# Last norm of a two-layer decoder trunk: first token tile by ScalarE, VectorE and GpSimd in blocks, second tile's first block shifted by VectorE

## The chip, the core and the metric

One core of one Trainium2 chip. The metric is the device time of one execution in microseconds (us). Five engines take part: TensorE (PE; its weight loads are PEld), VectorE (DVE), ScalarE (ACT), GpSimd (POOL) and SyncE (SP), which here only issues transfers. Each runs its own queue in order; they wait for one another with semaphores.

## What is computed

Two layers over 256 tokens of width 2048, all in f32: first latent attention, then a chunked delta rule, each beside a cross-attention into 256 memory tokens, each followed by a squared-ReLU MLP. After every half layer stands the same norm, and the last operation of the whole program is such a norm over the MLP's output:

```
def layer_norm(x, g, b):
    mu = jnp.mean(xf, -1, keepdims=True)
    var = jnp.mean(jnp.square(xf - mu), -1, keepdims=True)
    return ((xf - mu) * lax.rsqrt(var + LN_EPS) * g + b).astype(x.dtype)
...
    for i in range(DEPTH):
        ...
        x = layer_norm(ALPHA * x + y, ln1_g[i], ln1_b[i])
        ff = jnp.square(jax.nn.relu(x @ mlp_w1[i])) @ mlp_w2[i]
        x = layer_norm(ALPHA * x + ff, ln2_g[i], ln2_b[i])
    return x
```

## The kernel before

The 256 tokens are two token tiles of 128 (`TT` = 2, index `t`), one token per partition. The residual stream lies in `b.z` (128 x 2 x 2048, f32), cut into column blocks of `CN` = 512 (index `j`, four per tile); with two tiles that makes eight blocks to normalize and store at the end. Weights stream from HBM in chunks of 128 x 1024 (`raw`), which ScalarE (line 1290) and VectorE (line 1718) split in a high and a low part for three-pass products on TensorE.

In the last MLP group the last weight panel is ordered by halves of its columns (`final_panel`, from line 982): first 256 columns for both tiles, then the other 256 columns for tile 0, which raises `half_rows`, then those for tile 1. So tile 0 is complete some 6 us before tile 1. Behind it TensorE runs `final_shift` (line 1007): it puts the offsets b in four PSUM banks by a product with the identity (line 1011) and, when VectorE has built a diagonal matrix of -mean*rs for tile 1 (`diag`, line 1970), adds diag times the gains g (line 1014). Each product of 128 x 512 in f32 shows as two passes in the trace. So the bank j holds b - mean*rs*g.

VectorE works in `final_rows` (line 1921). `rows` adds a half panel's product to z and takes its statistics; `sums(t)` does it for a tile's last half, joins the statistics (line 1934), adds epsilon (line 1935) and raises `ln_mv`, and multiplies z by the gains (`gained`, line 1919; earlier columns were multiplied beside the last two panels by `mlp_group`). GpSimd raises the variance to the power -1/2 (`norm_rsqrt`, line 2473), and raises `ln_rs`. `factor_of_mean` (line 1940) then writes nmr = -mean*rs. For tile 0 VectorE builds the shift g*nmr + b of a block itself (`shift`, line 1945), then z*rs + shift (`scaled`, line 1950); blocks 0 and 1 before the sums of tile 1, blocks 2 and 3 after them, with the second rs and `diag` between those two. For tile 1 the shift comes from TensorE's bank, block by block (`fin_a`). Each finished block raises `fin`; SyncE waits for the blocks in the order of tile and block and stores each with one transfer of 128 x 512 (line 590, 256 KB). ScalarE and GpSimd do nothing else behind the last panel.

In the earlier norms (lines 1446 to 1454) ScalarE normalizes blocks as z*rs + nmr in one activation. `link` makes VectorE or GpSimd wait for its own operation before the next.

## Time and profile before

| what | value |
| --- | --- |
| median of 3 runs | 2344.99 us (2344.9 to 2345.16) |
| the profiled execution | 2345.13 us |
| its span, first to last instruction | 2343.4 us |
| TensorE busy | 2324.4 us, 99% |
| VectorE, ScalarE, GpSimd busy | 1425.5, 1058.5, 248.4 us |
| moved by transfers | 417.25 MB, mean 178 GB/s |

Times in the profile are in us from the span's start. Busy time is the engine's own; a mean over the whole span says little of the last ten microseconds, so these are read instruction by instruction.

### The profile page before, as it was taken

What the parts mean: (1) busy time and instruction counts of PE and PEld (TensorE: products, weight loads), DVE (VectorE), ACT (ScalarE), POOL (GpSimd) and SP (SyncE); (2) the same over time, 40 slices, a digit from 0 to 9 for tenths busy, and PEclk for the clock granted to TensorE, in tenths of its full rate; (3) what the DMA queues carried; (4) which work ended last, traced back from release to release, by engine and by line L of the source; (5) the groups of instructions that cost most, each with busy time, mean ns of one, the idle gap of its engine ahead of it and who ended that gap; (6) DMA issues with size and microseconds to landing.
All of it is one profiled execution on the core that took longest, in us unless ns stands there. A gap on an engine that the chain in (4) does not pass through costs nothing.

```text
span 2343.4 us, 37281 instructions
## 1 busy us (share of the span) xinstructions
PE 2324.4 (99%) x14601; PEld 2022.0 (86%) x14607; DVE 1425.5 (61%) x1544; ACT 1058.5 (45%) x1363; POOL 248.4 (11%) x254
## 2 busy tenths in 40 slices
PE   9999999999999999999999999999999999999999
PEld 8898888888888888888989899888888888888887
DVE  6654567555555555668666767566755555555557
ACT  4455454434434434435545445445443443443442
POOL 0052001000000000000032322200100100000000
PEclk9999999999999999999999999999999999999999
DMA  6663466666666566565544435354666566666664
GB/s 237 197 169 120 141 210 198 196 192 187 195 192 189 189 193 188 192 208 161 163 119 145 128 116 162 109 190 144 200 198 194 181 199 191 184 197 228 186 196 137
DMA packets 236683, 417.25 MB, mean 178 GB/s; under 512 B 23761, under 2 KB 46570, under 8 KB 234986
## 3 DMA queue, kind: packets, MB, share of 16 engines
q1 hardware_dynamic: 235162, 410.73, 56.5%
q10 hardware_dynamic: 1360, 4.19, 0.5%
q8 instruction: 123, 2.02, 0.4%
q14 instruction: 38, 0.31, 0.0%
HBM read 412.77 MB, written 2.10 MB: 177 GB/s over the span
## 4 chain that ended last, share of the span: by engine, by line
PE 95%; DVE 1%; DMA 1%; issue 1%; ACT 1%; POOL 0%; SPq 0%; POOLq 0%; DVEq 0%; ACTq 0%
PE quad L646 20%; PE quad L671 14%; PE quad L672 13%; PE quad L673 13%; PE quad L649 10%; PE quad L617 5%; PE quad L619 5%; PE quad L621 5%; DMA raw<-in_mem_w_kv 1%; PE quad L1139 1%; PE quad L724 1%; PE quad L822 1%; PE quad L894 1%; PE quad L896 1%; PE quad L895 1%
## 5 line engine op out<-in xcount | busy, mean ns | idle before, releaser
L1718 DVE TENSOR_TENSOR wlo<-raw,whi 128x1024 fp32r<-128x1024 f32 x760 | 983.2, 1301 | 700.9 <-ACT whi L1290 697.8
L1290 ACT ACTIVATE whi<-raw 128x1024 fp32r<-128x1024 f32 x760 | 800.8, 1058 | 887.2 <-PE quad L673 467.1
L646 PE MATMUL quad<-xs,whi 128*128 128x512 f32 x2048 | 646.2, 396 | 3.3 <-issue 1.7
L671 PE MATMUL quad<-whi,hh 128*128 128x512 f32 x1248 | 488.8, 392 | 1.0 <-POOL hl L2398 1.0
L673 PE MATMUL quad<-whi,hl 128*128 128x512 f32 x1248 | 485.9, 389 | 0.0
L672 PE MATMUL quad<-wlo,hh 128*128 128x512 f32 x1248 | 485.6, 389 | 0.0
L649 PEld LDWEIGHTS quad<-xs,wlo 128*128 128x128 f32 x2048 | 384.7, 188 | 90.4
L649 PE MATMUL quad<-xs,wlo 128*128 128x256 f32 x2048 | 402.4, 278 | 0.0
L646 PEld LDWEIGHTS quad<-xs,whi 128*128 128x128 f32 x2048 | 312.8, 189 | 4.7 <-issue 4.5
L671 PEld LDWEIGHTS quad<-whi,hh 128*128 128x128 f32 x1248 | 234.3, 188 | 50.1 <-POOL hl L2398 1.4
L673 PEld LDWEIGHTS quad<-whi,hl 128*128 128x128 f32 x1248 | 234.2, 188 | 49.0
L672 PEld LDWEIGHTS quad<-wlo,hh 128*128 128x128 f32 x1248 | 234.3, 188 | 48.0
L2479 POOL TENSOR_TENSOR hl<-relu,hh 128x1024 fp32r<-128x1024 f32 x32 | 81.6, 2551 | 1185.9 <-ACT hh L1500 1185.9
L617 PE MATMUL quad<-xs,whi 128*128 128x256 f32 x704 | 201.6, 286 | 0.0
L619 PE MATMUL quad<-xs,whi 128*128 128x256 f32 x704 | 199.1, 283 | 0.0
L621 PE MATMUL quad<-xs,wlo 128*128 128x256 f32 x704 | 199.1, 283 | 0.0
L617 PEld LDWEIGHTS quad<-xs,whi 128*128 128x128 f32 x704 | 134.9, 192 | 0.9 <-issue 0.5
L619 PEld LDWEIGHTS quad<-xs,whi 128*128 128x128 f32 x704 | 135.0, 192 | 0.0
L621 PEld LDWEIGHTS quad<-xs,wlo 128*128 128x128 f32 x704 | 135.0, 192 | 0.0
L2086 DVE TENSOR_TENSOR relu<-quad,low 128x1024 f32<-128x1024 f32 x32 | 39.2, 1225 | 47.8 <-ACT low L1496 47.8
L671 PE MATMUL quad<-whi,xs 128*128 128x512 f32 x160 | 64.2, 401 | 0.0
L673 PE MATMUL quad<-whi,xs 128*128 128x512 f32 x160 | 62.4, 390 | 0.0
(326 smaller groups left out, 2135.8 us busy)
## 6 DMA issues: line engine op xcount, KB each, us to landing
raw<-in_mlp_w SPq DMA_DIRECT2D x512, 512.0 KB
raw<-in_gdn_w_in SPq DMA_DIRECT2D x105, 512.0 KB
raw<-in_w_out SPq DMA_DIRECT2D x64, 512.0 KB
raw<-in_mem_w_kv SPq DMA_DIRECT2D x32, 512.0 KB
raw<-in_mla_w_in SPq DMA_DIRECT2D x25, 512.0 KB
raw<-in_mla_w_ukv SPq DMA_DIRECT2D x24, 256.0 KB
gb<-in_ln_g SPq DMA_DIRECT2D x4, 1024.0 KB, 7.7
gb<-in_ln_b SPq DMA_DIRECT2D x4, 1024.0 KB, 9.9
```

The costliest lines, as they stand in the source:

```text
L617: nc.tensor.matmul(o, b.whi[:, slot, k, cols], ah[:, kt, :], start=start, stop=False, skip_group_check=True)
L619: nc.tensor.matmul(o, b.whi[:, slot, k, cols], al[:, kt, :], start=False, stop=False, skip_group_check=True)
L621: last = nc.tensor.matmul(o, b.wlo[:, slot, k, cols], ah[:, kt, :], start=False, stop=stop, skip_group_check=True)
L646: last = nc.tensor.matmul(both, b.whi[:, slot, k, cols], b.xs[:, :, kt, :], start=start, stop=stop, skip_group_check=True)
L649: last = nc.tensor.matmul(ps[:, j, S:2 * S], b.wlo[:, slot, k, cols], b.xh[:, kt, :], start=False, stop=False, skip_group_check=True)
L671: nc.tensor.matmul(ps[:, t, 0:n], ah[:, kt, toks], hi[:, k, 0:n], start=start, stop=False)
L672: nc.tensor.matmul(ps[:, t, 0:n], ah[:, kt, toks], lo[:, k, 0:n], start=False, stop=False)
L673: last = nc.tensor.matmul(ps[:, t, 0:n], al[:, kt, toks], hi[:, k, 0:n], start=False, stop=stop)
L1290: nc.scalar.activation(b.whi[:, c % NSPLIT], b.raw[:, slot], ACT.Copy).then_inc(sem.hi_ready, 1)
L1718: nc.vector.tensor_tensor(b.wlo[:, c % NSPLIT], b.raw[:, c % NRAW], b.whi[:, c % NSPLIT].bitcast(F32), ALU.subtract).then_inc(sem.lo_ready, 1)
L2086: nc.vector.tensor_tensor(s_.rearrange("p (k s) -> p k s", s=S), quad_ps[(PANEL_AT[name] + u) % 2][:, :, 0:S], b.low[:, :, :], ALU.add).th ...
L2479: nc.gpsimd.tensor_tensor(b.hl[:, 4 * u:4 * u + 4, :].rearrange("p k s -> p (k s)"), b.relu[:, u % 2, :], b.hh[:, 4 * u:4 * u + 4, :].rear ...
```

## The change

`sums(0)` no longer multiplies by the gains, nor do the earlier steps for tile 0 (three of the six early multiplications, and one half block, go). When nmr of tile 0 is written, which now raises `ln_nmr`, ScalarE normalizes tile 0 in place, block by block in the order 0, 2, 1, 3, raising `ln_n`. VectorE then multiplies blocks 0 and 1 by g and adds b (`normed`), before the sums of tile 1; GpSimd does the same for blocks 2 and 3 (`last_block`): block 2 between the two rsqrt steps, block 3 behind the second. For tile 1 VectorE builds `diag` straight after the mean factor, then shifts and scales block 0 itself; TensorE's `final_shift` does blocks 1 to 3 alone. SyncE's waits follow: blocks 2 and 3 of tile 0 on the new semaphore `fin_pool`, the others on `fin`.

```diff
@@ -108,6 +108,8 @@
 
 OUT1_ORDER = [(0, 0), (0, 1), (0, 2), (0, 3), (1, 0), (0, 4), (1, 1), (0, 5), (1, 2), (1, 3), (0, 6), (0, 7),
               (1, 4), (1, 5), (1, 6), (1, 7)]
+NORM_ORDER = [0, 2, 1, 3]
+POOL_BLOCKS = [2, 3]
 OUT1_AHEAD = 1
 OUT1_BESIDE = [1, 1, 1, 1, 2, 2, 1]
 OUT1_EARLY = OUT1_AHEAD + sum(OUT1_BESIDE)
@@ -339,6 +341,7 @@
         self.hid_hi = signal("hid_hi")
         self.hid_lo = signal("hid_lo")
         self.fin = signal("fin")
+        self.fin_pool = signal("fin_pool")
         self.diag_set = signal("diag_set")
         self.fin_a = signal("fin_a")
         self.c_sum = signal("c_sum")
@@ -585,7 +588,10 @@
             mlp(1, "mlp1")
             for t in range(TT):
                 for j in range(4):
-                    sp.wait_ge(sem.fin, 4 * t + j + 1)
+                    if t == 0 and j in POOL_BLOCKS:
+                        sp.wait_ge(sem.fin_pool, POOL_BLOCKS.index(j) + 1)
+                    else:
+                        sp.wait_ge(sem.fin, 2 * t + j + 1)
                     c = slice(j * CN, (j + 1) * CN)
                     sp.dma_start(out[0, t * P:(t + 1) * P, c], b.z[:, t, c]).then_inc(sem.out_done, 16)
             sp.wait_ge(sem.out_done, 16 * 8)
@@ -1007,10 +1013,10 @@
             def final_shift():
 
                 pe.wait_ge(sem.gb_in, 32 * 4)
-                for j in range(4):
+                for j in range(1, 4):
                     nc.tensor.matmul(shift_banks[j], b.ident[:, :], b.gb[:, 1, j * CN:(j + 1) * CN], start=True, stop=False)
                 pe.wait_ge(sem.diag_set, 1)
-                for j in range(4):
+                for j in range(1, 4):
                     nc.tensor.matmul(shift_banks[j], b.diag[:, :], b.gb[:, 0, j * CN:(j + 1) * CN], start=False,
                                      stop=True).then_inc(sem.fin_a, 1)
 
@@ -1700,6 +1706,11 @@
             feed(UP * PANEL - OUT1_EARLY)
             norm(2, "ln1_1", CHUNK_AT["mlp1"])
             mlp(1, "mlp1", True)
+            act.wait_ge(sem.ln_nmr, 3 + 1)
+            for j in NORM_ORDER:
+                c = slice(j * CN, (j + 1) * CN)
+                nc.scalar.activation(b.z[:, 0, c], b.z[:, 0, c], ACT.Identity, bias=b.nmr[:, 0:1],
+                                     scale=b.rs[:, 0:1]).then_inc(sem.ln_n, 1)
 
 
         @block.vector
@@ -1922,6 +1933,7 @@
 
 
                 cols = [slice((UP - 1) * CN + i * S, (UP - 1) * CN + (i + 1) * S) for i in range(2)]
+                blocks = [slice(j * CN, (j + 1) * CN) for j in range(4)]
                 last_c = g * GCH + CHUNK_AT[name] + (u + 1) * PANEL
 
                 def rows(i, t):
@@ -1933,45 +1945,52 @@
                     link(rows(1, t))
                     link(nc.vector.bn_aggr(b.mv[:, t, :], b.stats[:, t, :, :].rearrange("p a c -> p (a c)")))
                     nc.vector.tensor_scalar(b.rs[:, t:t + 1], b.mv[:, t, 1:2], LN_EPS, None, ALU.add).then_inc(sem.ln_mv, 1)
-                    gained(t, cols[1])
+                    if t:
+                        gained(t, cols[1])
 
                 def factor_of_mean(t):
                     dve.wait_ge(sem.ln_rs, TT * 3 + t + 1)
-                    link(nc.vector.scalar_tensor_tensor(out=b.nmr[:, t:t + 1], in0=b.mv[:, t, 0:1], scalar=-1.0,
-                                                        in1=b.rs[:, t:t + 1], op0=ALU.mult, op1=ALU.mult))
+                    ins = nc.vector.scalar_tensor_tensor(out=b.nmr[:, t:t + 1], in0=b.mv[:, t, 0:1], scalar=-1.0,
+                                                         in1=b.rs[:, t:t + 1], op0=ALU.mult, op1=ALU.mult)
+                    if t:
+                        link(ins)
+                    else:
+                        ins.then_inc(sem.ln_nmr, 1)
+
+                def normed(j):
+                    zc = b.z[:, 0, blocks[j]]
+                    dve.wait_ge(sem.ln_n, 6 * 3 + NORM_ORDER.index(j) + 1)
+                    link(nc.vector.tensor_tensor(zc, zc, b.gb[:, 0, blocks[j]], ALU.mult))
+                    nc.vector.tensor_tensor(zc, zc, b.gb[:, 1, blocks[j]], ALU.add).then_inc(sem.fin, 1)
 
                 def shift(j):
-                    c = slice(j * CN, (j + 1) * CN)
-                    link(nc.vector.scalar_tensor_tensor(out=b.shift[:, j % 2, 0:CN], in0=b.gb[:, 0, c],
-                                                        scalar=b.nmr[:, 0:1], in1=b.gb[:, 1, c], op0=ALU.mult, op1=ALU.add))
-
-                def scaled(t, j, add_):
-                    c = slice(j * CN, (j + 1) * CN)
-                    nc.vector.scalar_tensor_tensor(out=b.z[:, t, c], in0=b.z[:, t, c], scalar=b.rs[:, t:t + 1], in1=add_,
+                    link(nc.vector.scalar_tensor_tensor(out=b.shift[:, 0, 0:CN], in0=b.gb[:, 0, blocks[j]],
+                                                        scalar=b.nmr[:, 1:2], in1=b.gb[:, 1, blocks[j]], op0=ALU.mult, op1=ALU.add))
+
+                def scaled(j, add_):
+                    zc = b.z[:, 1, blocks[j]]
+                    nc.vector.scalar_tensor_tensor(out=zc, in0=zc, scalar=b.rs[:, 1:2], in1=add_,
                                                    op0=ALU.mult, op1=ALU.add).then_inc(sem.fin, 1)
 
                 dve.wait_ge(sem.chunk_used, last_c - HALF)
                 for t in range(TT):
                     link(rows(0, t))
-                    gained(t, cols[0])
+                gained(1, cols[0])
                 dve.wait_ge(sem.half_rows, halves)
                 sums(0)
                 factor_of_mean(0)
-                for j in range(2):
-                    shift(j)
-                    scaled(0, j, b.shift[:, j % 2, 0:CN])
+                normed(0)
+                normed(1)
                 dve.wait_ge(sem.chunk_used, last_c)
                 sums(1)
-                for j in range(2, 4):
-                    shift(j)
-                    scaled(0, j, b.shift[:, j % 2, 0:CN])
-                    if j == 2:
-                        factor_of_mean(1)
-                        nc.vector.tensor_scalar(b.diag[:, :], b.ident[:, :], b.nmr[:, 1:2], None,
-                                                ALU.mult).then_inc(sem.diag_set, 1)
-                for j in range(4):
-                    dve.wait_ge(sem.fin_a, j + 1)
-                    scaled(1, j, shift_banks[j])
+                factor_of_mean(1)
+                nc.vector.tensor_scalar(b.diag[:, :], b.ident[:, :], b.nmr[:, 1:2], None,
+                                        ALU.mult).then_inc(sem.diag_set, 1)
+                shift(0)
+                scaled(0, b.shift[:, 0, 0:CN])
+                for j in range(1, 4):
+                    dve.wait_ge(sem.fin_a, j)
+                    scaled(j, shift_banks[j])
 
             def norm_factors(n):
 
@@ -2071,11 +2090,11 @@
                         if after_split is not None and u == 2 * UP - 1:
                             after_split(j)
                         k = (u - 2 * UP + 2) * 2 * TT + j
-                        if last_group and u >= 2 * UP - 2 and j < 2 * TT and k < (UP - 1) * TT:
+                        if last_group and u >= 2 * UP - 2 and j < 2 * TT and k < (UP - 1) * TT and k % TT:
 
                             dve.wait_ge(sem.gb_in, 32 * 4)
                             dve.wait_ge(sem.lo_ready, off + (c0 + NSPLIT + u * PANEL + j + 1))
-                            gained(k % TT, panel_cols(k // TT))
+                            gained(1, panel_cols(k // TT))
                     m = UP * GROUPS * l + u
                     if u < UP:
 
@@ -2467,8 +2486,8 @@
                 link(nc.gpsimd.tensor_copy(b.tric[r, :], b.tri[r, r]))
             nc.gpsimd.tensor_scalar(b.negtric[:, :], b.tric[:, :], -NEG, NEG, ALU.mult, ALU.add).then_inc(sem.masks_set, 1)
 
-            def norm_rsqrt(n):
-                for t in range(TT):
+            def norm_rsqrt(n, tiles=range(TT)):
+                for t in tiles:
                     pool.wait_ge(sem.ln_mv, TT * n + t + 1)
                     nc.gpsimd.tensor_tensor(b.rs[:, t:t + 1], b.rs[:, t:t + 1], b.mhalf[:, 0:1], ALU.pow).then_inc(sem.ln_rs, 1)
 
@@ -2542,7 +2561,18 @@
                 gdn(g)
             norm_rsqrt(2)
             mlp(1)
-            norm_rsqrt(3)
+            def last_block(i):
+
+                c = slice(POOL_BLOCKS[i] * CN, (POOL_BLOCKS[i] + 1) * CN)
+                pool.wait_ge(sem.ln_n, 6 * 3 + NORM_ORDER.index(POOL_BLOCKS[i]) + 1)
+                pool.wait_ge(sem.gb_in, 32 * 4)
+                link(nc.gpsimd.tensor_tensor(b.z[:, 0, c], b.z[:, 0, c], b.gb[:, 0, c], ALU.mult))
+                nc.gpsimd.tensor_tensor(b.z[:, 0, c], b.z[:, 0, c], b.gb[:, 1, c], ALU.add).then_inc(sem.fin_pool, 1)
+
+            norm_rsqrt(3, [0])
+            last_block(0)
+            norm_rsqrt(3, [1])
+            last_block(1)
 
 
 _INS = ["x", "mem", "positions", "mla_w_in", "mla_q_norm", "mla_w_uq", "mla_kv_norm", "mla_w_ukv", "gdn_w_in",
```

## Rows read from the trace of the kernel before

**Rows 1.** The page, part 4: the chain that ended last, shares by engine.

```profile
PE 95%; DVE 1%; DMA 1%; issue 1%; ACT 1%; POOL 0%; SPq 0%; POOLq 0%; DVEq 0%; ACTq 0%
```

**Rows 2.** That chain in order of time, its end: start us, us, what.

```profile
2335.62 0.30 DVE diag L1970
...
2335.97 3.71 PE quad L1014 x8
...
2339.71 0.75 DVE z L1950
```

**Rows 3.** Timeline of VectorE: start us, us, line, operation, out<-in, shapes, [idle before <-releaser].

```profile
2328.74 0.16 DVE L1940 SCALAR_TENSOR_TENSOR nmr<-mv,rs 128x1 f32<-128x1 f32 x1 [0.43 <-POOL rs L2473]
...
2332.34 0.42 DVE L1929 TENSOR_TENSOR z<-quad,z 128x256 f32<-128x256 f32 x1 [0.41 <-PE quad L992]
...
2333.58 0.15 DVE L1935 TENSOR_SCALAR rs<-mv 128x1 f32<-128x1 f32 x1
...
2338.85 0.75 DVE L1950 SCALAR_TENSOR_TENSOR z<-z,rs,quad 128x512 f32<-128x512 f32 x1
```

**Rows 4.** Timeline of GpSimd, same stretch.

```profile
2333.82 0.66 POOL L2473 TENSOR_TENSOR rs<-rs,mhalf 128x1 f32<-128x1 f32 x1 [5.11 <-DVE rs L1935]
```

**Rows 5.** Groups by line, 2318 to 2344: shapes xcount | busy us, mean ns | idle.

```profile
L1950 DVE SCALAR_TENSOR_TENSOR z<-z,rs,quad 128x512 f32<-128x512 f32 x4 | 3.0, 747 | 0.2
...
L1919 DVE TENSOR_TENSOR z<-z,gb 128x512 f32<-128x512 f32 x1 | 0.7, 694 | 0.1
```

**Rows 6.** View of the tile out: its stores' issues and landings.

```profile
L590 SPq DMA_DIRECT2D out<-z x8: 332/332/365, 2330.5 to 2340.5; - x8
...
DMA to landing us min/median/max: 2.3/2.5/2.9
```

**Rows 7.** Windows: length, each engine's busy us, last PEclk, DMA share, GB/s.

```profile
2336.50:2337.00 0.50, 0.50 (x3) 0.26 (x2) 0.47 (x2) 0.00 (x0) 0.00 (x0) 1.00 1.03 401
2338.25:2342.25 4.00, 1.42 (x4) 0.35 (x2) 1.98 (x3) 0.00 (x0) 0.00 (x0) 1.00 0.97 321
```

**Rows 8.** Timelines of VectorE and ScalarE in the third norm.

```profile
1618.15 0.15 DVE L1978 SCALAR_TENSOR_TENSOR nmr<-mv,rs 128x2 f32<-128x2 f32 x1
...
1618.34 1.52 ACT L1453 ACTIVATE z<-z,nmr,rs 128x512 f32<-128x512 f32 x2 [2.40 <-DVE nmr L1978]
```

**Rows 9.** Views of single lines: duration ns min/median/max, first and last start, shapes.

```profile
L1453 ACT ACTIVATE z<-z,nmr,rs x18: 798/802/815, 331.6 to 1629.7; 128x512 f32<-128x512 f32 x18
...
L2398 POOL TENSOR_TENSOR hl<-xf,hh x6: 1287/1292/1795, 1273.2 to 1536.1; 128x512 fp32r<-128x512 f32 x6
...
L1847 DVE TENSOR_SCALAR prob<-prob,rinv x40: 345/353/1349, 153.6 to 1540.0; 128x256 f32<-128x256 f32 x40
```

**Rows 10.** Timelines of VectorE and GpSimd where both work, three places.

```profile
1534.35 3.06 POOL L2398 TENSOR_TENSOR hl<-xf,hh 128x512 fp32r<-128x512 f32 x2 [15.58 <-ACT hh L1311]
1536.21 1.35 DVE L1847 TENSOR_SCALAR prob<-prob,rinv 128x256 f32<-128x256 f32 x1
...
1652.04 1.22 DVE L2003 TENSOR_TENSOR z<-z,gb 128x1024 f32<-128x1024 f32 x1
1652.17 3.36 POOL L2479 TENSOR_TENSOR hl<-relu,hh 128x1024 fp32r<-128x1024 f32 x1 [34.71 <-ACT hh L1500]
1653.18 3.44 DVE L1718 TENSOR_TENSOR wlo<-raw,whi 128x1024 fp32r<-128x1024 f32 x1
...
2248.74 2.43 POOL L2479 TENSOR_TENSOR hl<-relu,hh 128x1024 fp32r<-128x1024 f32 x1 [19.86 <-ACT hh L1500]
2249.64 2.61 DVE L1718 TENSOR_TENSOR wlo<-raw,whi 128x1024 fp32r<-128x1024 f32 x1 [0.94 <-ACT whi L1290]
```

**Rows 11.** Timeline of TensorE behind the last panel.

```profile
2332.14 3.60 PE L1011 MATMUL quad<-gb,ident 128*128 128x512 f32 x8
```

**Rows 12.** Windows behind TensorE's last pass, columns as in the windows above.

```profile
2339.80:2342.70 2.90, 0.00 (x0) 0.00 (x0) 0.65 (x1) 0.00 (x0) 0.00 (x0) 1.00 0.81 254
2342.90:2343.40 0.50, 0.00 (x0) 0.00 (x0) 0.00 (x0) 0.00 (x0) 0.00 (x0) 0.50 0.00 0
```

## The prediction

> **What bounds the kernel now.** The page first: the chain that ended last is TensorE for 95% of the span [rows 1]. No matrix product changes before the last panel ends, so the change can only act behind it. The chain in order of time [rows 2] shows where: when TensorE's last panel has ended, VectorE carries the end alone (the second token tile's sums from 2332.34 [rows 3], then blocks of the first tile), at 2335.62 it builds diag(-mean*rs), TensorE runs eight passes from 2335.97, and VectorE's last block starts at 2339.71. Below, times are us after 2300, so this is 32.34, 35.62, 35.97, 39.71. Behind the last block come its store and the end of the span at 43.4. So the 11.1 us from 32.34 to 43.4 are all there is to gain in.
>
> Inside it, two readings. VectorE works without a gap from the sums to diag [rows 2, 3], although rs of the second tile was ready at 34.48 (33.82+0.66 [rows 4]): diag waits behind shift and scale of the first tile's block 2. And the last block is held by TensorE: two passes take 0.86 us (3.74 less 2.88), VectorE's own block 0.75 [rows 5], and the third and fourth block start 2.88 and 3.74 us after TensorE's first pass [rows 2, 3]. The eight stores then follow: the last is issued at 40.5 and one takes 2.3 to 2.9 us to land [rows 6]; from 38.25 to 42.25 the transfer engines are full at 321 GB/s [rows 7], which is 0.81 us for each 0.262 MB store.
>
> **The change part by part.** *Removed.* On VectorE four shifts and four scalings of tile 0 (a scaling takes 0.75 us [rows 5], a shift is of the same form and size), and the gains on tile 0: three early ones of 512 columns and two of 256. The early ones lie in VectorE's slack beside TensorE and are worth nothing; if that cover were gone they would cost 0.7 us each. On TensorE two of eight passes of both kinds: the last block then starts 2.88 us after the first diag pass instead of 3.74, a gain of 0.86.
>
> *ScalarE's four normalizations* are the form of ScalarE's rows in the earlier norms: one takes 0.80 us, a pair 1.52, so 0.72 each in a row, starting 0.04 after the mean factor is written [rows 8, 9]. The factor of tile 0 ends at 28.90 [rows 3]: block 0 is ready at 29.74, block 2 at 30.46, block 1 at 31.18, block 3 at 31.90. ScalarE has nothing else to do here, and the same function ran on it without a table load; cost nothing beyond this latency.
>
> *The multiply and add per block.* On VectorE 0.69 us each [rows 5]; on GpSimd 512 columns with two inputs take 1.29 to 1.30 us when nothing is in the way [rows 9]. Four of each are wanted: two blocks per engine. If they ran side by side, VectorE would be through at 32.4 and GpSimd with block 2 at 33.2, before it is needed for the second rs at 33.8. They do not run side by side in this trace. At 1652.04 VectorE's multiply by gb (the very operation and tiles of the new step) ran 1.22 us, to 1653.26; GpSimd's operation started at 1652.17 took 3.36 instead of 2.43 and ended 1655.53, that is 2.27 after VectorE released it; VectorE's next, started 1653.18, took 3.44 instead of 1.22 and ended 1.09 after GpSimd. At 2249.64 VectorE took 2.61 beside a GpSimd operation that ended 2251.17, and even a one-input tensor_scalar, started 1536.21 beside a GpSimd pair that ended at 1537.41, took 1.35 instead of 0.35 [rows 9, 10]. So one waits for the whole of the other, and the waiter then needs its time less about 0.15 us: 0.55 for VectorE, 1.15 for GpSimd at 512 columns.
>
> The Trainium skill states this as a rule (SBUF — State Buffer, section "SBUF: two separate sides"): VectorE operations with two SBUF inputs or in a 2-port mode and GpSimd operations take one shared port pair as a lock, and whoever starts second waits out the whole instruction. The trace agrees, with the 2.61 and 3.36 us above. The rule speaks against this change, whose new work on both engines is of that kind.
>
> First tile, with that exclusion: VectorE multiplies block 0 from 29.77 to 30.46 and adds from 30.50 to 31.19. GpSimd wants block 2 at 30.54, runs to 32.34. VectorE's multiply of block 1 (ready 31.2) ends 32.89; GpSimd's add, wanted at 32.42, ends 34.04; VectorE's add ends 34.59. The other order at 30.5 gives 34.8. VectorE's queue is in order, so the second tile's sums, ready at 32.34, stand behind that add and start at 34.52: **+2.18**. This is the wait that takes the place of the removed shifts.
>
> Second tile: from the sums' start to the end of the variance row is 1.39 us (32.34 to 33.73 [rows 3]), then 0.09 to GpSimd and 0.66 for the power [rows 4]: rs at 36.65. Without new trouble the factor would be written by 36.83 and diag built at 36.87, against 35.62 before: the 0.93 won by not standing behind block 2 is inside the 2.18 already, net +1.25. From diag TensorE starts in 0.35 and the last block ends 2.88+0.75 later: 40.85, +0.39 against 40.46.
>
> But GpSimd's queue now holds block 3 right behind the power. If its multiply starts first (36.65 to 37.9), the factor ends at 38.0, GpSimd's add takes 38.0 to 39.2, diag is done at 39.35, TensorE starts at 39.4, the last block ends 39.4+2.88+0.75 = 43.03: +2.57. If the factor slips in first, the multiply holds diag until 38.13 and the add holds the new shift of block 0 until 39.25; shift, scale and three blocks at 0.71 to 0.75 end at 42.6 to 42.75: +2.2. No row here tells which of the two starts first, as they are released within 0.03 us; I take the middle, **+2.4**.
>
> *Stores.* SP now waits in the order of the blocks on two counters; block 3 of tile 0 (39.2 to 39.3) stands ahead of tile 1's, whose first is ready at 40.7, so nothing is held. The last five are 0.7 us or more apart, the last lands 2.5 us after issue as before: 0. Bounds: -0.2 (the 2.3 of a free queue) to +0.4 (the 2.9).
>
> *The sum.* The profiled run took 2345.13 us with a span of 2343.4, so 1.7 lie around the span, and stay. 2345.13 + 2.4 = 2347.5; the median of the runs is 0.14 below this run, so **2347.4**. Bounds of this case: 2346.9 (+2.1 with the short landing) to 2348.4 (+2.6, GpSimd's f32 output 0.1 dearer in four operations, long landing).
>
> **The rivals.** *A. They do run side by side; the change does what it says.* For it: nothing in the rows but that these tiles are 512 columns, not 1024. Then rs is at 34.48, diag from 34.69, TensorE from 35.04, last block 37.92 to 38.67, 1.8 earlier. But GpSimd ends block 3 only at 37.15, and four stores stand behind it in SP's order: first landing 39.5, four more at 0.65 (0.262 MB at the 401 GB/s of a lone store [rows 7]) to 0.81 each, last at 42.1 to 42.7 against 40.5+2.5 = 43.0. The stores become the bound: 2344.1 to 2344.7, say 2344.5.
>
> *B. Exclusion in the first tile alone*, VectorE's short steps of the second slipping ahead of GpSimd, or one of them held once (diag to 38.13, last block 41.82 by TensorE): +0.4 to +1.4, 2345.4 to 2346.4. Against it: GpSimd has no other work between the power and block 3.
>
> *C. Slower by more: TensorE's clock falls.* TensorE ends the b passes at about 34.9 (six instead of eight passes in 3.60 us from 32.14 [rows 11]) and stands until diag, at 38.1 to 39.4. At the end of this trace it stood from 39.68; the granted clock was still 1.00 (2.4 GHz) until 42.7 and 0.50 (1.2 GHz) after that [rows 12]. So a wait beyond some 3.0 us can meet the slow level, and this one is 3.2 to 4.5. Six passes at half rate cost up to 2.6 more: the last block starts 5.46 after TensorE, and ends at 44.4 or 45.6, +3.9 to +5.2: 2348.9 to 2350.2. It decides when diag comes later than about 37.9 and the fall lands in that gap; the one fall seen is no proof of where it would land. The Trainium skill (TensorE: Matmul & The Clock Gate, "HAM oscillation — how this bites in real kernels") states that waits in which TensorE stands bring it back to the slow level; the end of this trace agrees.
>
> **How the numbers follow.** Forecast 0.50, A 0.17, B 0.13, C 0.15, something unseen 0.05. The range takes the forecast with its bounds, A and B: 2344.1 to 2348.4, leaving C and the unseen out (0.20). A difference of 0.2%, 4.7 us, is about what a measurement of this kernel tells from no change. Forecast, A, B and half of C lie within it: 0.92. Slower by more: half of C, 0.07. Faster by more would need 4.7 of the last 11.1 us, which no case gives: 0.01.
>
> **What would show it.** Right: VectorE's and GpSimd's new multiplies and adds on tile 0 take 1.1 to 1.9 us instead of 0.69 and 1.29; the sums of tile 1 start near 34.5 after the last panel's end at 32.3; the gap from the power to diag is over 1 us; the last block ends near 43. A: all at their free times, and a queue of stores behind block 3. B: diag within 0.3 us of the power, or one wait there of 1.2. C: a granted clock of 0.5 under the diag passes, and passes of twice their spacing. The prediction is wrong at its root if the two engines' operations overlap in full.

## The result and the profile after

The changed kernel takes 2348.44 us (median of 22 runs, 2347.33 to 2351.13), the kernel before 2344.81 in the same comparison: 3.63 us more, ratio 1.0017 with a 95% interval of 1.0012 to 1.0023. The forecast was 2347.4 with a range up to 2348.4. The sign and most of the mechanism came as foretold; the size did not, and the reason is a term that the prediction had put among its rivals.

Executions differ by some microseconds in the 2300 us ahead of the last panel (in the profiled run of the changed kernel VectorE starts tile 0's last sums at 2325.51, in that of before at 2326.58). So what follows is measured within each profile, from the start of tile 0's last sums (the first row of `sums(0)`, which waits for TensorE) to the end of the span; call it the tail. Before: 2343.4 - 2326.58 = 16.82. After: 2346.2 - 2325.51 = 20.7, which is 3.9 more. The last panel's end is 5.7 us behind the start of the tail in both. The rows where the tail starts, before and after, and VectorE's last blocks before (they end 13.88 us into the tail) and after (17.99):

```profile
2326.58 0.42 DVE L1929 TENSOR_TENSOR z<-quad,z 128x256 f32<-128x256 f32 x1 [0.87 <-PE quad L992]
...
2337.28 3.18 DVE L1950 SCALAR_TENSOR_TENSOR z<-z,rs,quad 128x512 f32<-128x512 f32 x4
```

```profile
2325.51 0.42 DVE L1941 TENSOR_TENSOR z<-quad,z 128x256 f32<-128x256 f32 x1 [1.20 <-PE quad L998]
...
2341.89 1.61 DVE L1972 SCALAR_TENSOR_TENSOR z<-z,rs,quad 128x512 f32<-128x512 f32 x2 [0.92 <-PE quad L1020]
```

VectorE in the changed kernel, timeline of the tail (start us, us, line, operation, out<-in):

```profile
2328.61 0.69 DVE L1963 TENSOR_TENSOR z<-z,gb 128x512 f32<-128x512 f32 x1 [0.88 <-ACT z L1712]
2329.34 0.69 DVE L1964 TENSOR_TENSOR z<-z,gb 128x512 f32<-128x512 f32 x1
2330.02 1.73 DVE L1963 TENSOR_TENSOR z<-z,gb 128x512 f32<-128x512 f32 x1
2331.78 1.64 DVE L1964 TENSOR_TENSOR z<-z,gb 128x512 f32<-128x512 f32 x1
2333.34 0.41 DVE L1941 TENSOR_TENSOR z<-quad,z 128x256 f32<-128x256 f32 x1
...
2335.50 1.21 DVE L1953 SCALAR_TENSOR_TENSOR nmr<-mv,rs 128x1 f32<-128x1 f32 x1 [0.43 <-POOL rs L2492]
2336.74 1.37 DVE L1987 TENSOR_SCALAR diag<-ident,nmr 128x128 f32<-128x128 f32 x1
```

GpSimd, the same stretch:

```profile
2329.36 1.84 POOL L2569 TENSOR_TENSOR z<-z,gb 128x512 f32<-128x512 f32 x1 [1.83 <-ACT z L1712]
2331.28 1.59 POOL L2570 TENSOR_TENSOR z<-z,gb 128x512 f32<-128x512 f32 x1
2334.81 0.66 POOL L2492 TENSOR_TENSOR rs<-rs,mhalf 128x1 f32<-128x1 f32 x1 [1.94 <-DVE rs L1947]
2335.44 1.26 POOL L2569 TENSOR_TENSOR z<-z,gb 128x512 f32<-128x512 f32 x1
2336.77 1.26 POOL L2570 TENSOR_TENSOR z<-z,gb 128x512 f32<-128x512 f32 x1
```

Read the two side by side. GpSimd's multiply of block 2, started 0.02 us behind VectorE's add, takes 1.84 instead of 1.29 [rows 9]; then VectorE's multiply takes 1.73 instead of 0.69, GpSimd's add 1.59, VectorE's add 1.64. The sums of tile 1 start at 2333.34, 7.83 us into the tail; before it was 2332.34 - 2326.58 = 5.76 [rows 3]. Behind the power, GpSimd's multiply of block 3 comes first: the mean factor, 0.16 us of work, takes 1.21, and `diag` 1.37 instead of 0.30 [rows 2].

TensorE behind that (timeline), then windows of it (us, busy of PE, PEld, DVE, ACT, POOL, then the granted clock, transfer share, GB/s):

```profile
2338.17 4.54 PE L1020 MATMUL quad<-gb,diag 128*128 128x512 f32 x6 [4.36 <-DVE diag L1987]
```

```profile
2338.00:2338.50 0.50, 0.33 (x1) 0.33 (x2) 0.50 (x2) 0.00 (x0) 0.04 (x1) 0.76 0.00 0
2338.50:2341.50 3.00, 3.00 (x4) 1.13 (x4) 1.78 (x3) 0.00 (x0) 0.00 (x0) 0.50 0.45 175
2341.50:2342.00 0.50, 0.50 (x2) 0.19 (x1) 0.11 (x1) 0.00 (x0) 0.00 (x0) 0.82 0.30 119
2342.00:2343.00 1.00, 0.71 (x2) 0.00 (x0) 0.89 (x2) 0.00 (x0) 0.00 (x0) 1.00 0.53 203
```

TensorE stood for 4.36 us, and the granted clock fell to 0.50 (1.2 GHz) just as the six diag passes began; it was back at 1.00 for the last of them. They take 4.54 us.

### The profile page after: what moved, and what is told of

The parts are those of the page before. It is cut to its first block, busy times and chain, and to the rows that moved or that the text cites. A ratio compares the mean times of both kernels' runs of the same rounds, so it can differ in the third digit from the quotient of the medians.

```text
span 2346.2 us, 37272 instructions
## 1 busy us (share of the span) xinstructions
PE 2325.4 (99%) x14597; PEld 2023.2 (86%) x14603; DVE 1427.4 (61%) x1536; ACT 1061.2 (45%) x1367; POOL 253.2 (11%) x258
## 4 chain that ended last, share of the span: by engine, by line
PE 65%; issue 30%; POOL 2%; DVE 1%; DMA 1%; ACT 1%; SPq 0%; ACTq 0%; POOLq 0%; DVEq 0%
PE quad L652 10%; PE quad L677 9%; PE quad L679 9%; PE quad L678 9%; PE quad L655 5%; PE quad L623 5%; PE quad L625 5%; PE quad L627 5%; POOL hl L2498 1%; DMA raw<-in_mem_w_kv 1%; PE quad L1145 1%; PE quad L828 1%; PE quad L902 1%; PE quad L900 1%; PE quad L901 1%
```

## The experiments

Two theories. **T**: VectorE's and GpSimd's operations on two SBUF tiles exclude each other, in a first meeting ahead of the sums (2.07 us) and a second ahead of `diag` (2.1 us), and the wait that this makes for TensorE lets its clock fall as a second, smaller part. Rivals: **C alone**, the clock is the loss; **V**, the detour over ScalarE makes tile 0 late, whatever GpSimd does. All experiments are edits of the changed kernel. Times are medians; the kernel before, run beside them, had 2344.45 in the first two sets and 2344.59 in the third.

| run | median us | tail us (its start and the span's end, less 2300) | sums of tile 1 in the tail, later than before by | nmr, diag us | six diag passes us |
| --- | --- | --- | --- | --- | --- |
| before | 2344.81 | 16.82 (26.58, 43.4) | - | 0.15, 0.30 | (eight) 3.70 |
| changed | 2348.44 | 20.7 (25.51, 46.2) | +2.07 | 1.21, 1.37 | 4.54 |
| e1 no work on the blocks | 2342.80 | 15.0 (29.64, 44.6) | +0.09 | 0.16, 0.28 | 2.84 |
| e2 filled gap | 2346.87 | 19.1 (26.05, 45.2) | +2.08 | 1.21, 1.37 | 2.84 |
| e3 block 3 after diag | 2347.44 | 20.0 (26.88, 46.9) | +2.07 | 0.16, 0.28 | 4.43 |
| e4 VectorE alone | 2345.52 | 17.6 (26.26, 43.9) | +0.09 | 0.16, 0.29 | 2.84 |
| e5 both blocks after diag | 2345.85 | 17.9 (27.16, 45.1) | +0.08 | 0.16, 0.29 | 2.84 |
| e6 one block, apart | 2344.55 | 16.85 (27.25, 44.1) | 0.00 | 0.16, 0.29 | 2.84 |
| e7 GpSimd only writes | 2343.47 | 15.9 (25.79, 41.7) | +0.09 | 0.16, 0.75 | 2.84 |
| e8 changed, again | 2348.64 | 20.7 (27.08, 47.8) | +2.06 | 1.21, 1.37 | 4.52 |
| e9 block 2 alone, filled | 2344.11 | 16.9 (26.59, 43.5) | +2.07 | 0.16, 0.29 | 2.84 |
| e10 block 3 alone, filled | 2345.21 | 17.15 (25.65, 42.8) | +0.09 | 1.21, 1.37 | 2.84 |
| e11 PSUM blocks | 2344.03 | 16.5 (25.60, 42.1) | +0.01 | 0.16, 0.29 | (four, one each) 1.46 |

The tail and the rows are exact to some 0.05 us; a median of ten runs is not (ratios have intervals of about +-0.1%, 2 us), so the reading goes by the rows, and the medians are a check on it.

**e1, GpSimd's work on the blocks left out.**

```diff
-                link(nc.gpsimd.tensor_tensor(b.z[:, 0, c], b.z[:, 0, c], b.gb[:, 0, c], ALU.mult))
-                nc.gpsimd.tensor_tensor(b.z[:, 0, c], b.z[:, 0, c], b.gb[:, 1, c], ALU.add).then_inc(sem.fin_pool, 1)
+                nc.gpsimd.engine_nop().then_inc(sem.fin_pool, 1)
```

> GpSimd's four multiplies and adds on blocks 2 and 3 of tile 0 are left out (these blocks stay without gain and offset); its waits and its signals to the stores stay. T (VectorE and GpSimd exclude each other): the second tile's sums start within 0.1 us of the end of the last panel instead of 2.1 after it, the mean factor takes 0.15 us instead of 1.21, diag 0.29 instead of 1.37, TensorE's gap before diag is under 1 us and its clock stays at 1.00; the last block ends 1.8 us earlier than in the kernel before, counted from the panel's end; about 2343 us. V (the detour over ScalarE is what is late): the sums still start 1 us or more after the panel's end, about 2345.5. C alone (TensorE's clock is the whole loss): the time falls only by what the clock gives back, about 2346.8, and the VectorE rows stay long.

Measured 2342.80 us and a tail of 15.0. VectorE, timeline of e1:

```profile
2334.88 0.69 DVE L1964 TENSOR_TENSOR z<-z,gb 128x512 f32<-128x512 f32 x1
2335.49 0.42 DVE L1941 TENSOR_TENSOR z<-quad,z 128x256 f32<-128x256 f32 x1
...
2337.65 0.16 DVE L1953 SCALAR_TENSOR_TENSOR nmr<-mv,rs 128x1 f32<-128x1 f32 x1 [0.43 <-POOL rs L2492]
2337.85 0.28 DVE L1987 TENSOR_SCALAR diag<-ident,nmr 128x128 f32<-128x128 f32 x1
```

Every long row is back at its free length with ScalarE's part unchanged, and the tail is 1.8 shorter than before. V falls: the detour leaves the sums 0.09 us late. The 1.8 us is what the change would bring if blocks 2 and 3 cost nothing.

**e2, TensorE's gap filled.**

```diff
+                for _ in range(4):
+                    nc.tensor.matmul(shift_banks[0], b.ident[:, :], b.gb[:, 1, 0:CN], start=True, stop=True)
                 pe.wait_ge(sem.diag_set, 1)
```

> The changed kernel with four more products of identity and offsets (eight passes, 3.4 us) into a PSUM bank that nobody reads, in TensorE's gap before diag. T with the clock as a second, smaller part: the granted clock is 1.00 under the six diag passes, which take 2.6 us instead of 4.5; VectorE's and GpSimd's waits stay as they are (sums 2.1 us late, factor 1.2, diag 1.4); 1.0 to 1.7 us less than the changed kernel, about 2347.2, with a smaller spread between runs. C alone: back to about 2345.

TensorE and VectorE, timelines of e2:

```profile
2334.19 3.60 PE L1019 MATMUL quad<-gb,ident 128*128 128x512 f32 x8
2338.71 2.84 PE L1022 MATMUL quad<-gb,diag 128*128 128x512 f32 x6 [0.92 <-DVE diag L1989]
```

```profile
2336.04 1.21 DVE L1955 SCALAR_TENSOR_TENSOR nmr<-mv,rs 128x1 f32<-128x1 f32 x1 [0.43 <-POOL rs L2494]
2337.28 1.37 DVE L1989 TENSOR_SCALAR diag<-ident,nmr 128x128 f32<-128x128 f32 x1
```

The passes take 2.84 us again while VectorE's waits stay to the hundredth. The tail is 19.1: the clock was 1.6 us of the 3.9, the exclusion the other 2.28. C alone falls, and so does a reading without C.

**e3, block 3 only when diag is written.**

```diff
             norm_rsqrt(3, [1])
+            pool.wait_ge(sem.diag_set, 1)
             last_block(1)
```

> GpSimd starts block 3 of tile 0 only when diag is written. T: factor 0.15 us and diag 0.29, TensorE's gap about 2.3 us and no fall of the clock; the multiply and add of block 3 now collide with the shift or the scaling of tile 1's block 0 instead (one of them 1.2 us longer), the last block ends about 3.0 us earlier than in the changed kernel; about 2345.4. The sums stay 2.1 us late. If the order of GpSimd's work does not matter, 2348.4 as before.

Missed: 2347.44 and a tail of 20.0, where 3.0 less than the changed kernel's had been expected. VectorE's and GpSimd's timelines, TensorE's, and the windows around the fall:

```profile
2338.04 1.64 DVE L1972 SCALAR_TENSOR_TENSOR z<-z,rs,relu 128x512 f32<-128x512 f32 x1
2339.60 0.73 DVE L1972 SCALAR_TENSOR_TENSOR z<-z,rs,quad 128x512 f32<-128x512 f32 x1
```

```profile
2337.43 1.70 POOL L2569 TENSOR_TENSOR z<-z,gb 128x512 f32<-128x512 f32 x1 [0.59 <-DVE diag L1987]
2339.21 1.59 POOL L2570 TENSOR_TENSOR z<-z,gb 128x512 f32<-128x512 f32 x1
```

```profile
2332.44 2.74 PE L1017 MATMUL quad<-gb,ident 128*128 128x512 f32 x6
2337.40 4.43 PE L1020 MATMUL quad<-gb,diag 128*128 128x512 f32 x6 [2.23 <-DVE diag L1987]
```

```profile
2335.50:2337.00 1.50, 0.00 (x0) 0.00 (x0) 1.00 (x5) 0.00 (x0) 0.65 (x1) 1.00 0.89 343
2337.00:2337.50 0.50, 0.10 (x1) 0.10 (x1) 0.46 (x3) 0.00 (x0) 0.07 (x1) 0.72 0.06 21
2337.50:2340.50 3.00, 3.00 (x4) 1.41 (x5) 2.80 (x3) 0.00 (x0) 2.92 (x2) 0.50 0.00 0
```

The factor and diag are free, as expected, and the meeting moved to the scaling (1.64). But the clock fell in this gap too, which was only 2.2 us long (0.72 in the second window puts the fall at 2337.2, 2.0 us after TensorE's last pass at 2335.2), and the passes take 4.43 us: the last block ends 15.74 us into the tail, 2.25 earlier than in the changed kernel and not 3.0. The other part of the miss lies behind that block. Five stores are issued from 2340.83 to 2342.69, and from the last block to the end of the span it takes 4.2 us, where the changed kernel has 2.7. And the next scaling, with its shift in PSUM, takes 0.73 us inside GpSimd's add of 2339.21: an operation with one input in SBUF and one in PSUM is not held.

**e4, VectorE does blocks 2 and 3 as well**, behind diag (GpSimd keeps the powers alone).

```diff
                 nc.vector.tensor_scalar(b.diag[:, :], b.ident[:, :], b.nmr[:, 1:2], None,
                                         ALU.mult).then_inc(sem.diag_set, 1)
+                normed(2)
+                normed(3)
                 shift(0)
```

> GpSimd does nothing on the blocks; VectorE does blocks 2 and 3 of tile 0 too, behind diag and ahead of tile 1's block 0; ScalarE as in the change. T: no wait of either kind, the sums start at the panel's end, diag is written 0.9 us earlier than in the kernel before, clock 1.00; VectorE becomes the bound with 2.7 us for the two blocks, last block about 41.3 on the clock of the trace of before against 40.5; about 2345.6, 2.8 less than the changed kernel. V: the sums start 1 us late, 2346.6.

2345.52 us, tail 17.6: as expected, VectorE is the bound, 0.8 us over before. So GpSimd's help was wanted, and ScalarE's part by itself wins nothing: VectorE still has two operations a block, a multiply and an add where it had a shift and a scaling.

**e5, both powers first, both blocks behind diag**, stores in the order in which blocks come.

```diff
...
-            norm_rsqrt(3, [0])
+            norm_rsqrt(3)
+            pool.wait_ge(sem.diag_set, 1)
             last_block(0)
-            norm_rsqrt(3, [1])
             last_block(1)
```

The lines not shown put SyncE's stores in that order.

> GpSimd does both powers first and both its blocks only when diag is written; the stores are issued in the order in which the blocks come. T: no exclusion ahead of diag, so the sums start at the panel's end (VectorE's four operations on blocks 0 and 1 take 0.69 us each), factor 0.15, diag 0.29, gap of TensorE under 1 us, clock 1.00; behind diag tile 1's shift or scaling is held once or twice by 1.2 us, and GpSimd's last add ends some 0.5 us later than the last block of the kernel before. From the start of tile 0's last sums to the end of the span 17.2 us, where the kernel before has 16.82 and the changed one 20.71; about 2344.9. If the order on GpSimd is not what matters, 19 or more.

The rows ahead of diag are free and GpSimd's last add ends 14.51 us into the tail, as worked out (2341.67 - 2327.16), but the tail is 17.9, 0.7 over the 17.2 expected. View of the tile out in e5:

```profile
DMA to landing us min/median/max: 2.3/2.7/3.5
```

The expectation had taken the 2.3 us of a lone store; here five are issued within 2.6 us, from 2339.13 on, and from GpSimd's last add to the end of the span it takes 3.4.

**e6, GpSimd has block 3 alone and meets no two-input operation.** Its multiply waits for VectorE's blocks 0 and 1, its add for tile 1's scaled block 0; VectorE does block 2 behind diag.

```diff
...
+            pool.wait_ge(sem.fin, 2)
+            link(nc.gpsimd.tensor_tensor(b.z[:, 0, c], b.z[:, 0, c], b.gb[:, 0, c], ALU.mult))
+            norm_rsqrt(3, [1])
+            pool.wait_ge(sem.fin, 4)
+            nc.gpsimd.tensor_tensor(b.z[:, 0, c], b.z[:, 0, c], b.gb[:, 1, c], ALU.add).then_inc(sem.fin_pool, 1)
...
```

The lines not shown have ScalarE take the blocks in the order 0 to 3, put the stores in the order of the blocks, and add `normed(2)` behind diag.

> GpSimd keeps block 3 alone, and works only where VectorE has no operation with two inputs in SBUF: its multiply when VectorE has ended blocks 0 and 1 (beside the sums), its add when tile 1's block 0 is scaled (beside the scalings with a PSUM input); VectorE does block 2 behind diag; stores in the order of the blocks. T: no operation of either engine is longer than alone, GpSimd 1.29 us and VectorE 0.69 to 0.75; last block 0.6 us earlier than in the kernel before, 16.3 us from tile 0's last sums to the end; about 2343.9, too little for the timed runs to tell from before. If exclusion reaches operations with one SBUF input and one in PSUM too, the sums or the scalings are held by 1 us and it is slower than before.

GpSimd and VectorE, timelines of e6:

```profile
2333.26 1.27 POOL L2567 TENSOR_TENSOR z<-z,gb 128x512 f32<-128x512 f32 x1 [3.99 <-DVE z L1961]
...
2338.57 1.27 POOL L2570 TENSOR_TENSOR z<-z,gb 128x512 f32<-128x512 f32 x1 [3.37 <-DVE z L1969]
```

```profile
2334.26 0.15 DVE L1944 TENSOR_SCALAR rs<-mv 128x1 f32<-128x1 f32 x1
2334.33 0.48 DVE L1927 TENSOR_TENSOR z<-z,gb 128x256 f32<-128x256 f32 x1
...
2338.41 2.06 DVE L1969 SCALAR_TENSOR_TENSOR z<-z,rs,quad 128x512 f32<-128x512 f32 x3
```

Beside the sums and beside the PSUM scalings both engines run at full speed, but for one small meeting: the gains on the last half block, which have two SBUF inputs, take 0.48 instead of 0.42 us at the end of GpSimd's multiply. The last block ends 13.22 us into the tail (2340.47 - 2327.25) against 13.88 before, 0.66 earlier, as expected. The end of the tail did not follow: 16.85. From the last block to the end of the span it takes 3.6 us here and 2.94 before, with three stores issued within a microsecond.

**e7, GpSimd as busy, but reading nothing from SBUF.**

```diff
-                link(nc.gpsimd.tensor_tensor(b.z[:, 0, c], b.z[:, 0, c], b.gb[:, 0, c], ALU.mult))
-                nc.gpsimd.tensor_tensor(b.z[:, 0, c], b.z[:, 0, c], b.gb[:, 1, c], ALU.add).then_inc(sem.fin_pool, 1)
+                if i:
+                    pool.wait_ge(sem.fin_pool, 1)
+                link(nc.gpsimd.memset(b.low[:, 0:4, :].rearrange("p k s -> p (k s)"), 0.0))
+                nc.gpsimd.memset(b.low[:, 0:4, :].rearrange("p k s -> p (k s)"), 0.0).then_inc(sem.fin_pool, 1)
```

> The changed kernel with GpSimd's four multiplies and adds replaced by memsets of 128x1024 into a buffer that nobody reads any more (about 1.05 us each by the 0.525 of 128x512), so that GpSimd is as busy at the same places but reads nothing from SBUF; blocks 2 and 3 of tile 0 stay without gain and offset. If only reading excludes (as the Trainium skill has it, SBUF — State Buffer, section SBUF: two separate sides: against a GpSimd op that reads SBUF): VectorE's operations keep 0.69, 0.15 and 0.29 us, 15.0 us from tile 0's last sums to the end, about 2343. If any GpSimd operation with SBUF excludes: sums 1.7 us late, factor and diag about 1 us each, 18 us or more, about 2346.

VectorE and GpSimd, timelines of e7:

```profile
2330.31 0.69 DVE L1963 TENSOR_TENSOR z<-z,gb 128x512 f32<-128x512 f32 x1
...
2333.80 0.16 DVE L1953 SCALAR_TENSOR_TENSOR nmr<-mv,rs 128x1 f32<-128x1 f32 x1 [0.43 <-POOL rs L2492]
2333.99 0.75 DVE L1987 TENSOR_SCALAR diag<-ident,nmr 128x128 f32<-128x128 f32 x1
```

```profile
2329.63 0.96 POOL L2571 MEMSET low<- 128x1024 f32 x1 [1.81 <-ACT z L1712]
2330.64 0.96 POOL L2572 MEMSET low<- 128x1024 f32 x1
...
2333.72 0.94 POOL L2571 MEMSET low<- 128x1024 f32 x1
```

The multiply at 2330.31, beside the first two memsets, and the factor at 2333.80, inside the third, take their free 0.69 and 0.16 us: VectorE's two-input operations did not wait for a GpSimd operation that only writes. (The memsets also write another buffer; that is not the reason, for in [rows 10] the two engines held each other on different buffers.) But diag, a tensor_scalar with one SBUF input, takes 0.75 and ends 0.08 us after the memset. The Trainium skill (SBUF — State Buffer, section "SBUF: two separate sides") names just these two kinds, two inputs against reading GpSimd operations alone and the 2-port mode against all; the rows agree on the first, and on the second if diag runs in such a mode, which no row here shows. The tail of 15.9, not 15.0, is half diag's wait (0.46, by which the last block too is later than in e1); the other half lies behind the last block, from which to the end it takes 3.3 us here and 2.8 in e1.

**e8, the changed kernel again**, with no edit.

> The changed kernel once more. T: VectorE's and GpSimd's rows as in the first profile (sums 2.1 us late, factor 1.21, diag 1.37), since nothing in them is left to chance; TensorE's clock is: it may fall at another place in the gap or behind it, so that the six diag passes take from 2.8 us (no fall) to 4.5, and the time from tile 0's last sums to the end lies between 19.1 and 20.8 us. If the fall were fixed by the kernel it would come 4.3 us after the last pass again.

TensorE's timeline of e8:

```profile
2339.73 4.52 PE L1020 MATMUL quad<-gb,diag 128*128 128x512 f32 x6 [4.35 <-DVE diag L1987]
```

VectorE's and GpSimd's rows are the same to 0.02 us, and the clock fell again as the passes began, 4.35 us after the last pass: the sign that had been given for a fall fixed by the kernel. One repetition does not prove that, nor was it shown that the fall varies from run to run. The timed runs speak for a fall in every execution: their granted clock, a mean over the whole execution, is 0.998 or 0.999 in all 32 of the changed kernel and all 11 of e3 (0.999 in the profiles with the fall), and 1.000 in 10 of 11 of e2.

**e9 and e10, one meeting at a time**, with two products in TensorE's gap so that the clock stays up. GpSimd's step for the block left out becomes a signal alone (block index 1 in e9, 0 in e10):

```diff
+                if i == 1:
+                    nc.gpsimd.engine_nop().then_inc(sem.fin_pool, 1)
+                    return
                 link(nc.gpsimd.tensor_tensor(b.z[:, 0, c], b.z[:, 0, c], b.gb[:, 0, c], ALU.mult))
```

> The changed kernel with GpSimd doing block 2 alone (block 3's multiply and add are left out, that block stays without gain and offset), and two products (four passes) that nobody reads in TensorE's gap, so that the clock stays out of it. Only the first meeting of the two engines is left. T: sums 2.1 us late, factor 0.16 and diag 0.29 us, clock 1.00; from tile 0's last sums to the end 15.0 (no work on the blocks) + 2.07 = 17.1 us. If the second meeting were the whole loss: 15.0.

> The same with GpSimd doing block 3 alone (block 2's multiply and add are left out). Only the second meeting is left. T: sums at the panel's end, factor 1.2 and diag 1.4 us; 15.0 + 2.1 = 17.1 us from tile 0's last sums to the end, clock 1.00. With the first meeting's 2.07 this makes the 19.10 of the filled gap: the two add up. If they overlap, one of the two runs has less than 17.

VectorE, timelines of e9 and e10 (the sums of tile 1, then the factor):

```profile
2334.42 0.41 DVE L1943 TENSOR_TENSOR z<-quad,z 128x256 f32<-128x256 f32 x1
...
2336.57 0.16 DVE L1955 SCALAR_TENSOR_TENSOR nmr<-mv,rs 128x1 f32<-128x1 f32 x1 [0.44 <-POOL rs L2494]
```

```profile
2331.50 0.42 DVE L1943 TENSOR_TENSOR z<-quad,z 128x256 f32<-128x256 f32 x1
...
2333.66 1.21 DVE L1955 SCALAR_TENSOR_TENSOR nmr<-mv,rs 128x1 f32<-128x1 f32 x1 [0.43 <-POOL rs L2494]
```

Tails 16.9 and 17.15 against 15.0 without GpSimd's work: +1.9 and +2.15. Both on top of 15.0 make 19.05, the 19.1 of e2. The two meetings add up, and no third thing is needed for the exclusion's part. So the 3.9 us of the change are -1.8 (e1), +1.9 and +2.15 for the two meetings, and +1.6 for the clock.

**e11, a version after these runs.** As e6, but TensorE supplies the shift for all four blocks of tile 1, in one pass each, so that behind diag only block 2 of tile 0 has two SBUF inputs.

```diff
...
+                for j in range(4):
+                    nc.tensor.matmul(shift_banks[j], b.xl[:, 0, 0:P], b.xh[:, 2 * j:2 * j + 2, :].rearrange("p k s -> p (k s)"),
+                                     start=False, stop=True).then_inc(sem.fin_a, 1)
...
-                shift(0)
-                scaled(0, b.shift[:, 0, 0:CN])
-                for j in range(1, 4):
-                    dve.wait_ge(sem.fin_a, j)
+                normed(2)
+                for j in range(4):
+                    dve.wait_ge(sem.fin_a, j + 1)
                     scaled(j, shift_banks[j])
...
```

`b.xl` holds diag, `b.xh` the gains copied by ScalarE; the lines not shown make these copies, order the stores and let GpSimd's add wait for block 2.

> A version after what the runs showed: as the one with block 3 alone on GpSimd, and tile 1's four blocks all take their shift from TensorE, so that behind diag VectorE has only operations with a PSUM input besides block 2 of tile 0, and GpSimd's add meets none of them. For that the diag products take one pass each: diag and a copy of the gains made by ScalarE (beside the last panel) are in TensorE's rounded f32 format, which changes the small product of mean and gain in its last bits. T: the last block ends 12.6 us after the start of tile 0's last sums (13.88 in the kernel before, 13.22 in the version with block 3 alone), all VectorE and GpSimd operations as short as alone; the stores then are the bound, six within 3 us: 15.9 to 16.3 us to the end against 16.82; about 2343.8, too little for the timed runs to tell. If scalings with a PSUM input exclude GpSimd too, one of them takes 1.2 us longer.

VectorE, GpSimd, and the stores of e11 (timelines, then the view of the tile out):

```profile
2335.33 2.71 DVE L1975 SCALAR_TENSOR_TENSOR z<-z,rs,quad 128x512 f32<-128x512 f32 x4
```

```profile
2335.49 1.27 POOL L2574 TENSOR_TENSOR z<-z,gb 128x512 f32<-128x512 f32 x1 [1.92 <-DVE z L1967]
```

```profile
DMA to landing us min/median/max: 2.3/2.8/3.5
```

The last block ends 12.44 us into the tail (2338.04 - 2325.60), 1.44 earlier than before, yet the tail is 16.5, 0.3 shorter (15.9 to 16.3 had been expected): from the last block to the end it takes 4.0 us instead of 2.94, the stores landing up to 3.5 us after issue. At 2344.03 against 2344.59 (ratio 0.9998, 0.9988 to 1.0007) it can't be told from the kernel before by time. That the tail has little more to give with these transfers is argued from this one run, not shown.

## Why the prediction was wrong, point by point

- *The exclusion, and the order in which the engines get their turn*: right. Working from rows of 128x1024 operations [rows 10] it set the sums 2.18 us late (measured 2.07), the waiter ending 0.55 (VectorE) and 1.15 us (GpSimd) behind the other (measured 0.55 and 1.12), and for GpSimd first behind the power TensorE's start at 39.4 and the last block's end at 43.03 on the clock of before. With the gap filled (e2) they are 39.24 and 42.87. The forecast's +2.4 stands beside 2.28 in e2. Rival B, one wait or none in the second tile, falls on the same rows: factor and diag both waited.
- *Which of the two starts first behind the power*: left open with 0.37 us between them; GpSimd did in every profile. Its multiply even starts 0.03 us before the power's row ends.
- *TensorE's clock*: this step failed. The text saw the gap (3.2 to 4.5 us; measured 4.36), named the fall and priced it, but put it apart as rival C with 0.15, because the one fall in the trace of before came 3.0 us after the last pass [rows 12] and "is no proof of where it would land". The likeliest case should have had it in its sum: it added 1.6 us in both profiles of the changed kernel. In the profiles falls came 2.0 (e3), 3.1 (before) and 4.4 us (changed, e8) after TensorE's last pass, and behind the last diag pass of e5 only after 5.2 (the granted clock still 1.00 at 2343.7). So "beyond some 3.0 us", read from a single fall, was no limit: a gap of 2.2 us met a fall, and the length of the gap alone does not tell when one comes.
- *The price of the fall*: too high. Six passes at half rate were taken, 2.6 us; the clock came back while they ran, and they lost 4.54 - 2.84 = 1.70, of which 1.6 reached the end. C's lower end, +3.9, is what the profile shows, but by luck: it took the factor ahead of GpSimd's multiply, which did not happen, with a price 0.9 us too high.
- *The stores*: no cost in the changed kernel, as said (landing 2.3 to 2.7 us, the last blocks being far apart). In e3, e5, e6 and e11, where blocks end close together, it takes 3.4 to 4.2 us from the last block to the end of the span, instead of 2.7 to 2.9; the expectations for e5, e6 and e11 were short by 0.2 to 0.7 us.
- *Rival A and the 0.93 us for diag*: in e1, without GpSimd's work on the blocks, diag comes 0.83 us earlier in the tail than before and the last block 1.7, near A's 1.8. With that work placed as in the change, none of it is had.
- *The range* ended at 2348.4 because it left C out; with the clock in the sum it would have reached some 2350. Its 0.1 us for GpSimd's f32 output was not there: alone these operations take 1.26 to 1.27, not 1.29. And a difference that a measurement can tell was put at 4.7 us; the 3.63 here stand clear of no change.

## What to carry to other kernels

Handing elementwise work with two SBUF inputs to GpSimd while VectorE runs the same kind was no parallel work here: each waited for the other's whole instruction, and a step of 128x1 on the path took 1.21 us instead of 0.16. Place GpSimd's operation beside VectorE's operations with a PSUM input or statistics, which it did not hold in e6 and e11. And when a change makes TensorE wait for microseconds ahead of work on the path, put the slow clock into the sum and not beside it.

## What the runs showed that had not been expected

The clock fell after a wait of only 2.0 us in e3. The tensor_scalar of 128x128 that builds diag is held by GpSimd even when that only writes (0.75 us in e7), which a two-input operation is not (0.69); the tensor_scalar of 128x1 that adds epsilon is not held even by a GpSimd multiply (0.15 us in e6). And the stores take back what the blocks win: taking 1.44 us off the last block (e11) shortened the tail by 0.3.
